# Three edits to the order of loads and small products in an eight-core macaron encoder block

## The edit

The halo goes alone through four slots instead of five. The loads of half 1's tokens wait for the first half of the first weight slot instead of all of it; the fifth slot's load waits for the last of these token loads instead of the third; the tables wait for the fourth slot instead of the fifth. The squares of half 1 are queued after the first slot's products instead of the second's, and their products with ones come one `tick` sooner. In the attention, the eighth product of the pool's linear map moves from the end of the sixth round to the end of the eighth (n is 40). In the last quarters the eight final scalings of a quarter are no longer emitted in one piece: they are queued in pairs behind whatever `spread` holds, and in the second quarter one more of the list is taken at each step.

```diff
         def load_first_a1():
             for kp in range(4):
                 P.op("sp", dma_fn(xs[:, 2 * kp:2 * kp + 2, 512:1024], xTv[:, 2 * kp:2 * kp + 2, 1024:1536]),
-                     reads=[B_ring[0]], writes=[B_x[2 * kp][1], B_x[2 * kp + 1][1]], dma=f"xa{kp}")
+                     reads=[B_head], writes=[B_x[2 * kp][1], B_x[2 * kp + 1][1]], dma=f"xa{kp}")
         def load_tables():
-            P.op("sp", dma_fn(biasT...), btd), reads=[B_ring[4]], writes=[B_bias], dma="bia")
+            P.op("sp", dma_fn(biasT...), btd), reads=[B_ring[3]], writes=[B_bias], dma="bia")
...
-                extra = {4: [B_x[2][1]], 5: [B_x[4][1]]}.get(nslot[0], [])
+                extra = {4: [B_x[2][1]], 5: [B_x[6][1]]}.get(nslot[0], [])
...
-                        norm_square(get(kc), bufs[kc], kc, NB[2], 1, done if kc == 7 else None)
+                        norm_square(get(kc), bufs[kc], kc, NB[2], lag, done if kc == 7 else None)
...
                 def finish():
                     (Ln and Exp of the quarter's statistic)
-                    for kc in range(8):
+                    spread.extend([lambda k0=k0: scale(k0) for k0 in (0, 2, 4, 6)])
+                    if q == 1:
+                        drain()
+
+                def scale(k0):
+                    for kc in (k0, k0 + 1):
                         P.op("dve", (lambda e, kc=kc: e.scalar_tensor_tensor(...
                         if kc % 2: (the store of two rows of channels)
                 put_late(qi, 2, ones_mm)
                 tick()
+                if q == 1 and spread:
+                    spread.pop(0)()
...
-                if i == 25:
+                if i == n - 5:
                     pool_one()
...
         def second_half(jp):
-            if jp == 1:
+            if jp == 0:
                 for lo in (0, 3, 6):
                     side_work.append(lambda lo=lo: [th() for th in a1_feeds[lo:lo + 3]])
         a1_feeds = far_norm(lambda kc: xs_ap(kc, 1), [B_x[kc][1] for kc in range(8)], 1,
-                            lambda: apply_xs(1, G1), summed=False)
-        ffn_up(1, (0, 1), head=5, between=second_half, loaded=loaded,
+                            lambda: apply_xs(1, G1), summed=False, lag=0)
+        ffn_up(1, (0, 1), head=4, between=second_half, loaded=loaded,
```

More of the change, by code:

```diff
@@ L327, in load_first_a1 @@
                 P.op("sp", dma_fn(xs[:, 2 * kp:2 * kp + 2, 512:1024], xTv[:, 2 * kp:2 * kp + 2, 1024:1536]),
-                     reads=[B_ring[0]], writes=[B_x[2 * kp][1], B_x[2 * kp + 1][1]], dma=f"xa{kp}")
+                     reads=[B_head], writes=[B_x[2 * kp][1], B_x[2 * kp + 1][1]], dma=f"xa{kp}")
         def load_tables():
-            P.op("sp", dma_fn(biasT[:].rearrange("p h q -> p (h q)"), btd), reads=[B_ring[4]], writes=[B_bias], dma="bia")
+            P.op("sp", dma_fn(biasT[:].rearrange("p h q -> p (h q)"), btd), reads=[B_ring[3]], writes=[B_bias], dma="bia")
             P.op("sp", dma_fn(cct[:], ccd), writes=[B_cc], dma="ccs")
@@ L548, in fed_norm, with far_norm @@
             return feed
-        def far_norm(get, bufs, r, then=None, acc=None, summed=True):
+        def far_norm(get, bufs, r, then=None, acc=None, summed=True, lag=1):
             th = []
@@ L628, in end_quarter @@
             pc = NB[1 + q] * 512
+            ra = rtmp[:, t0:t0 + 256]
             for m, sl in slots:
@@ L649, in finish @@
                 def finish():
-                    ra = rtmp[:, t0:t0 + 256]
                     P.op("act", lambda e: e.activation(out=ra, in_=ps[:, pc:pc + 256], func=AF.Ln, scale=1.0 / D,
```

## The program it belongs to

```python
x = x + 0.5 * swiglu(rmsnorm(x, g1), wg1, wu1, wd1)      # 1024 -> 2816 -> 1024
h = rmsnorm(x, g2)
u = h @ w_in                                             # pool | q | k | v, 512 each
y_pool = pool_mixer(u_pool, pool_w, pool_scale) @ w_branch_pool   # windows 2, 4, 8, 16
y_attn = chunk_attention(q, k, v, rel_bias) @ w_branch_attn       # own chunk of 64 + 8 before
gates = sigmoid(h @ w_gate + b_gate)
x = x + (gates_A * y_pool + gates_B * y_attn) @ w_out
x = x + 0.5 * swiglu(rmsnorm(x, g3), wg2, wu2, wd2)
out = rmsnorm(x, gF)
```

## The kernel as it stood

| | |
|---|---|
| time, median of 3 | 1526.66 us |
| time of the profiled execution | 1526.86 us |
| its span (slowest core) | 1525.2 us |
| spans of the 8 cores | 1517.6 to 1525.2 us |
| TensorE busy | 1485.1 us (97%) |
| VectorE / ScalarE / GpSimd busy | 35% / 30% / 4% |
| TensorE in the chain that ended last | 93% of the span |
| TensorE waiting for a weight slot at L400 (in all) | 4.2 us, once |
| TensorE waiting at L388 for scaled tokens (in all) | 3.7 us, 7 times |

### Its profile

How to read it: one execution, slowest core, us unless ns; L and a number is a source line. 1 busy time by engine, 2 the same in 40 slices (tenths; PEclk the granted TensorE clock), 3 DMA queues, 4 the chain that set the end, 5 groups by cost and what they waited for, 6 DMA issues and landing times.

```text
span 1525.2 us, 20633 instructions; the slowest of 8 cores (1517.6 to 1525.2 us)
## 1 busy us (share of the span) xinstructions
PE 1485.1 (97%) x7598; PEld 672.3 (44%) x7598; DVE 541.1 (35%) x872; ACT 463.0 (30%) x696; POOL 66.3 (4%) x129
## 2 busy tenths in 40 slices
PE   6899999999999999999999999999999999999996
PEld 2344444444444444444444444444444444444444
DVE  2213234212436555313245311124626555111124
ACT  3312211311347633212222311111457534111112
POOL 0000000000000000000000000000000000000000
PEclk9899999999999999999999999999999999999998
DMA  8673244998650443543264983344420643443323
GB/s 193 145 138 66 40 78 87 186 181 148 109 103 6 83 84 63 131 83 66 39 135 79 195 212 57 56 76 79 91 56 2 112 84 56 83 83 56 59 39 111
DMA packets 32481, 142.88 MB, mean 94 GB/s; under 512 B 2816, under 2 KB 5248, under 8 KB 21888
## 3 DMA queue, kind: packets, MB, share of 16 engines
q0 software_dynamic: 18000, 115.09, 42.8%
q1 hardware_dynamic: 14384, 26.48, 5.3%
HBM read 248.25 MB, written 8.39 MB: 168 GB/s over the span
## 4 chain that ended last, share of the span: by engine, by line
PE 93%; DMA 3%; DVE 2%; ACT 1%; issue 1%; DVEq 0%; SPq 0%; POOL 0%; ACTq 0%; POOLq 0%
PE ps L400 79%; PE ps L388 5%; PE ps L871 4%; PE ps L958 2%; PE ps L920 2%; DMA xs<-xT 1%; DMA ring<-wst 1%; DVE hs L505 1%; PE ps L456 1%; PE ps L433 1%; DVE xs L657 0%; ACT L499 0%; DVE ftmp L460 0%; DVE xs L505 0%; ACT rtmp L499 0%
## 5 line engine op out<-in xcount | busy, mean ns | idle before, releaser
L400 PE MATMUL ps<-hs,ring 128*128 128x512 bf16 x3672 | 807.9, 381 | 4.2 <-DMA ring<-wst 4.2
L400 PEld LDWEIGHTS ps<-hs,ring 128*128 128x128 bf16 x3672 | 360.4, 98 | 442.0 <-issue 13.1
L400 PE MATMUL ps<-areg,ring 128*128 128x512 bf16 (+1 forms) x2004 | 434.8, 372 | 0.0
L585 DVE TENSOR_TENSOR areg<-ftmp,ps 128x512 bf16<-128x512 f32 x198 | 135.9, 688 | 531.7 <-PE ps L400 503.8
L400 PEld LDWEIGHTS ps<-areg,ring 128*128 128x128 bf16 x2004 | 195.6, 98 | 221.0 <-issue 1.0
L583 ACT ACTIVATE ftmp<-ps 128x512 f32<-128x512 f32 x198 | 118.2, 597 | 518.9 <-PE ps L400 505.3
L318 POOL DMA_DIRECT2D ring<-wst x125 | 66.1, 529 | 1396.2 <-PE ps L400 1051.3
L599 DVE SCALAR_TENSOR_TENSOR xs<-ps,xs 128x512 f32<-128x512 f32 x69 | 47.6, 691 | 165.8 <-PE ps L400 139.5
L445 ACT ACTIVATE sqt<-xs 128x512 bf16<-128x512 f32 x56 | 35.2, 629 | 217.1 <-DVE xs L599 217.1
L928 DVE TENSOR_TENSOR ps<-ps,biasT 128x512 f32<-128x512 f32 (+1 forms) x80 | 47.0, 588 | 87.2 <-PE ps L920 87.2
L871 PE MATMUL ps<-hs,ring 128*64 128x512 bf16 x512 | 67.4, 385 | 2.1 <-ACT areg L842 2.1
(11 more groups left out here) (84 smaller groups left out, 617.1 us busy)
## 6 DMA issues: line engine op xcount, KB each, us to landing
ring<-wst POOLq DMA_DIRECT2D x81, 1024.0 KB, 8.4
ring<-wst POOLq DMA_DIRECT2D x40, 704.0 KB, 6.3
xs<-xT SPq DMA_DIRECT2D x3, 2048.0 KB, 24.4
outT<-xs SPq DMA_DIRECT2D x12, 512.0 KB, 22.6
areg<-xT SPq DMA_DIRECT2D x3, 1536.0 KB, 10.9
xs<-xT SPq DMA_DIRECT2D x8, 512.0 KB, 11.5
outT<-xs SPq DMA_DIRECT2D x8, 256.0 KB, 4.2
ring<-wst POOLq DMA_DIRECT2D x2, 512.0 KB, 9.3
```

What stands on the lines that cost most here:

```text
L400: ins = t.matmul(out_ap, l, r, start=(i == 0), stop=(i == n - 1))
L585: P.op("dve", (lambda e, bu=bu, ti=ti, j=j: e.tensor_tensor(out=a_ap(j, s), in0=ftmp[:, ti, :], in1=bank_ap(bu), op=ALU.mult)), reads=[B_t ...
```

## A guess before measuring

TensorE, busy 97% of the span with no product removed, was the bound; only start pauses and the tail could give. Terms 3.9 + 3 + 1.5 = 8.4, less about 1 for contention, gave 1519 us, range 1512 to 1526 (8 in 10).

## Timing with the edit

The kernel now needs 0.88% less time.

The changed kernel takes 1513.3 us (median) against 1526.88 us; the ratio is 0.9912 (95% interval 0.9889 to 0.9934), so about 13.5 us less. The forecast was 1519, in a range of 1512 to 1526. The profiled spans fall from 1525.2 to 1511.4 us, by 13.8. In some executions of most kernels here a die shows a lower granted clock and the time is longer (the changed kernel once, 1677.38 us at 0.89 to 0.91 on cores 4 to 7); medians are over all executions of a kernel, while ratios, intervals and profiles leave those out.

The account below looks back on a forecast made before the run.

Parts of the forecast that it names:

- Half 1's pause: Before half 1's first product: TensorE's five waits for its scalings, 3.0 us in all, go; gain 3 us.
- The fourth slot: TensorE's pause at 43.5 us: sooner tokens and ones-products ahead shrink it to 1.5 us, half the slow stretch regained; 3.9 us.
- The 1 us set aside for contention: Taken off the summed gains of 8.4 us: about 1 us for contention.
- The pool product: In each of two blocks, the moved product fills a pause of under 0.5 us; not in the sum.
- The end: Behind the last large product: with scalings in pairs, the residual add ends 1.5 us or more sooner, stores with it.
- start 6.9: Start of the span: the terms 3.9 us (fourth slot) and 3 us (waits before half 1).
- The way to the other side: At the start: token loads take bandwidth, early ones-products hold TensorE; pauses of 4 us each at slow rate, 1531 us.

## Looking back

### Why the prediction was right in direction and 6 us short

**The main cause.** Of the 13.8 us by which the profiled span fell, 7.45 lie at the start, before the first product behind the first pass of the first feed-forward. The edits to the start bring them by themselves: with these alone the kernel took 1519.85 us against 1527.49. What counts among them is that the norm's statistic of the second 512 tokens (half 1) is finished sooner. On the core that ended last, 16 large products stood between the last of the products with ones that sum its squares and half 1's first product before the change, and 32 after it. With four slots kept and the squares put back behind the second slot, none stood between: the kernel took 1530.34 and 1530.75 us, and the first pass ended 10.3 us later on the mean of the cores. With the tokens asked for late again (1519.65 us), or five slots for the halo (64 products between, 1520.43 us), it did not end later. The rest is 2.25 us in the attention and 4.1 at the end.

One thing stays open. The squares move one slot ahead, but with four slots instead of five half 1 does too. So the 16 products of distance gained come, by the program's order, from emitting the products with ones one `tick` sooner. No run tried that `tick` alone, with five slots and the squares in their old place. It might have removed half 1's waits by itself. The shorter pause before the fourth slot does need the earlier squares: without them only three of the eight products with ones stood ahead of it.

**Half 1's pause: right, priced too low.** The prediction said that five waits of 3.0 us in all at half 1's first products would go, since the statistic comes a whole slot sooner. They went (measured against half 1 it is half a slot, as said above), but they were worth more, because the products behind them ran at the lower clock level for a while. On the core that ended last before the change, 84.57 us passed from the end of the fifth slot's products (65.20) to the next small product with ones (L456, 149.77):

```profile
61.15 0.59 PE L433 MATMUL ps<-sqt,ones_bf 128*128 128x512 bf16 x2
61.58 3.62 PE L400 MATMUL ps<-hs,ring 128*128 128x512 bf16 x16
65.53 0.38 PE L388 MATMUL ps<-hs,ring 128*128 128x512 bf16 x1 [0.33 <-DVE hs L505]
...
70.97 78.96 PE L400 MATMUL ps<-hs,ring 128*128 128x512 bf16 x360
149.77 0.38 PE L456 MATMUL ps<-sqt,ones_bf 128*128 128x512 bf16 x1
```

These are 368 products. After the change 400 products took 86.33 us between the same two places (55.98 to 142.31), 0.2158 each, and at that pace 368 take 79.4: the waits cost 5.15 us. On its neighbour the stretch took 86.04, so 6.6, and over the eight cores the cost was 4.6 to 6.6. The windows of that neighbour before the change show it (us, busy time and count of TensorE, of its weight loads, VectorE, ScalarE and GpSimd, granted clock as a share of full speed, DMA share, GB/s):

```profile
58.00:64.00 6.00, 2.97 (x10) 0.73 (x9) 5.67 (x9) 1.48 (x2) 0.00 (x0) 0.87 0.28 92
64.00:70.00 6.00, 6.00 (x17) 2.26 (x16) 0.69 (x1) 0.60 (x1) 0.00 (x0) 0.57 0.01 3
```

TensorE is busy for 2.97 of 6 us, and in the next 6 us the granted clock is 0.57 of 2.4 GHz, mostly its 1.2 GHz level, with 17 products where about 28 fit at full speed (6 / 0.2158). After the change, on a core that nothing stops at the fourth slot, the same place reads 1.00:

```profile
50.00:56.00 6.00, 5.78 (x28) 2.47 (x27) 3.81 (x6) 0.60 (x1) 0.00 (x0) 1.00 0.97 314
56.00:62.00 6.00, 6.00 (x30) 2.68 (x29) 1.28 (x2) 1.19 (x2) 0.53 (x1) 1.00 0.91 235
```

The Trainium skill's page "TensorE: Matmul & The Clock Gate", section "Part 1: The HAM clock gate", says that the clock granted depends on how busy the engine has been lately. The trace agrees: 0.57 behind the half-idle stretch, 1.00 where there is none. The prediction applied this to the pause before the fourth slot and forgot it for the five waits.

**The fourth slot: wrong mechanism, half the size.** For TensorE's pause before the fourth weight slot the prediction let the sooner request of half 1's tokens close 1.6 us of the DMA engines' slack. It closed nothing: on the latest core the slot landed at 47.39 us where it had landed at 47.68, and its load was issued at 36.46 where it had been at 36.25. The pause still shrank, from 4.20 to 2.22 us, because all eight products with ones now stand ahead of it. The slow stretch behind it shrank as well: its excess was 2.46 us (6.08 for 16 products, less 3.62) and is 1.68 (8.75 for 32, less the 7.07 that 32 took on core 2):

```profile
47.13 7.07 PE L400 MATMUL ps<-hs,ring 128*128 128x512 bf16 x32 [1.95 <-DMA ring<-wst]
```

From that, 0.67 us is to be taken for a new wait for the squares (36.79 us). With that the pause is worth 2.1 us and not the 3.9 of the prediction. Over the whole start the two errors cancel by luck: 6.9 forecast, 5.15 + 2.1 measured in these two places, 7.45 in all. The 1 us set aside for contention was not lost.

**The pool product: the sign right, the mechanism missed.** The prediction said that the moved product would fill a pause of under 0.5 us per block, and left it out of the sum. In truth it had made a pause: at the end of the sixth of the attention's eight rounds it stood shortly before a product of the gates (L871), which waited 1.0 us in each of the two blocks until ScalarE had finished with the pool products. At the end of the last round no gate product follows. The list of waits before the change already held the line (waited for: us in all, times, longest):

```profile
PE ps L871 <- ACT areg L842: 2.1, 2, 1.0
```

After the change it is gone, and the stretch from the carry products to the last large product is 2.25 to 2.3 us shorter on every core. In the program the gate product shares only a bank of PSUM with ScalarE's instruction, which would make the bank the cause. That is read from the program and not shown: with the product at the end of the seventh round the kernel took 1529.32 us, since there it met another pool product and made a wait of 1.8 us with it.

**The end: one half seen.** The prediction said that the last residual add would end 1.5 us or more sooner, and the stores with it. The add did: 0.53 us behind the last large product instead of 2.31, 1.78 sooner. But the stores gained 2.3 us more. SyncE issues in order, and before the change the four stores of half 0 (the first 512 tokens of the last block; the second 512 go in two quarters) stood behind those of the first of the two last quarters, because they were queued only after half 0's fourth pair was scaled. Nothing was stored until 1510.74 us, and then 4.2 MB had to leave while the DMA engines were 94% and 100% busy:

```profile
1512.00:1518.00 6.00, 1.24 (x9) 0.58 (x6) 3.88 (x10) 1.64 (x4) 0.00 (x0) 0.92 0.94 321
1518.00:1524.00 6.00, 0.00 (x0) 0.00 (x0) 2.38 (x7) 0.00 (x0) 0.00 (x0) 0.50 1.00 356
```

The change queues the first quarter's scalings in pairs behind half 0's last pair, and so half 0's stores come first and begin at 1494.39 us of a span that is 13.8 us shorter. Queuing the stores pair by pair in the kernel before, with VectorE's order left alone, took the time from the last scaling to the end from 4.83 to 2.58 us and the kernel from 1527.7 to 1525.31 us (ratio 0.9984, interval 0.9972 to 0.9995).

The Trainium skill's page "DMA: Bandwidth & Descriptors", section "Anatomy of one DMA — SWDGE (gpsimd) path", says that a DMA's wait for a semaphore is done by the issuing sequencer before dispatch. The section is on GpSimd's path; on SyncE's queue the trace agrees: with three pairs of half 0 scaled by 1507.3 us, no store was issued before 1510.74.

**The sum.** Forecast: start 6.9, pool 0, end 1.5, less 1 for contention, 7.4, told as 1519. Measured: 7.45, 2.25 and 4.1. The step that failed is the end's term (1.5 for 4.1: the wait of finished stores in SyncE's queue was not seen), then the pool product's, which was not in the sum. The way to the other side, pauses from contention for the early loads, did not come: 0.67 us of waiting for squares was all of it on the core that ended last.

### What to carry to other kernels

Price a stutter of short waits before a matrix product with the slow products behind it as well: here 3.0 us of waits cost 4.6 to 6.6. When a product waits for a statistic, count the large products between the statistic's last input and that product: here none, 16 and 32 of them gave waits of 5.4, 3.0 and at most 0.2 us. When a change reorders an engine's work near the end, read the store queue's first issue too, since a queue that issues in order can hold finished results behind unfinished ones. And where TensorE is 97% busy, follow each line of its list of waits to the instruction that ends it, even at 1 us: the small product that seems to fill a pause may be what makes it.

### What the runs showed of the hardware that was not expected

In most neighbouring pairs the pause before the fourth slot falls on one core more than on the other, and which one changes from run to run. Before the change, cores 1, 3, 4 and 7 waited 4.2, 5.1, 4.5 and 5.1 us, and cores 0, 2, 5 and 6 waited 0, 0, 2.7 and 0.4. After it, cores 0, 2 and 4 waited 2.3, 1.9 and 2.2 us and cores 1, 3 and 5 not at all, while cores 6 and 7 waited 0.6 each (core 6 also 0.9 for the second slot). So the metric, the slowest core, is set by the losers of the pairs: the carry products of core 1 moved from 280.13 to 267.47 us and those of core 0 only from 274.66 to 272.32, under the same change. Why one of the two wins was not tried.

The Trainium skill's page "HBM Reference", section "Specifications (TRN2)", says that the two cores of a domain share its bandwidth. The waits of the pairs fit that; no run here shows which cores share a domain.
